# The end of a hybrid decoder layer: the down bias as one product of 96 stacked rows, biases behind projections, the last expert rows from a buffer of their own, tile 0's expert rows in two halves

## The chip, the cores and the metric

The kernel runs on one core of a Trainium2 chip. The core has five engines that run side by side and wait for each other by semaphores: TensorE (PE, matrix products into the PSUM banks), VectorE (DVE) and ScalarE (ACT), which work elementwise on SBUF and PSUM, GpSimd (POOL) and SyncE (SP), which here mostly issue DMA transfers. Each engine works through its own list of instructions in order. The metric is device microseconds (us) of one execution.

## The reference

One layer of a decoder for 512 prompt rows and 8 sample rows (520 tokens, 1024 columns, all float32). After two mixers and their output projection follows a mixture of experts, top 4 of 32, and then what this change is about:

```
h = h + moe(rmsnorm(h))          # moe: sum over 4 experts e of  gate_e * (swiglu(x @ w_gu[e] + b_gu[e]) @ w_dn[e] + b_dn[e])
gate = sigmoid(rmsnorm(h, g_ple) @ w_ple_gate)          # 1024 x 1024
h = h + gate * (p @ w_ple_proj)                         # p: 256 columns a token
y = rmsnorm(h, g_final)
```

The bias b_dn is not added block by block. Since the gates of a token are known, sum_e gate_e * b_dn[e] is a product of a [tokens x 32] table of gates with the [32 x 1024] biases: the "down bias" of the kernel.

## The kernel before, in words

Precision is kept by splitting. A float32 operand x is stored as a high part x_hi, which is x rounded to the type F32R, and a low part x - x_hi; a product is hi*hi + hi*lo + lo*hi, three matmuls in F32R (`product`, line 73). ACT makes the high parts, DVE the low ones. Transposes and the down bias use plain float32 matmuls.

Tokens go in five tiles: four of 128 rows and tile 4 with the 8 sample rows. The expert blocks (128 routed rows each; nb of them) run in a loop before the stretch of the change; a block's result is copied from PSUM to `y_sb` by ACT (`y_out`, line 1246) and scattered by POOL to a DRAM table `expert_rows` at slot numbers that POOL loads first (`store`, line 947). `y_out` of a block waits until the store of the block before has read `y_sb`.

The end, by engine, with the order written out by hand (there is no planner):

- SP loads, in its list order: gains, the sample's embedding input, the gate matrix w_ple_gate in two column halves w = 0, 1, w_ple_proj, the prompt's embedding input, `b_down` (32 x 1024), the last block's four down weight pieces (`down(nb - 1)`), `gain_f` (the final gain, copied to 128 partitions), and `h_in` (the rows of h). When all rows are stored (`y_stored`), it loads `y_in`, the four expert rows of each token, tile by tile into two buffers in turn; tile 0 in two transfers, experts 0, 1 and experts 2, 3. At the end it stores the output tiles.
- PE: `turn_inputs(t)` transposes tile t's gates and embedding inputs; `down_bias(t)` is the bias product, into banks 4 and 5; `project(t)` the product with w_ple_proj, 12 matmuls into banks 6 and 7; `turn_f(t)` transposes h of a tile, 8 transposes; `gate_product(t, w)` is the product with half w of the gate matrix, 24 matmuls for tiles 0 to 3 and 16 for tile 4 (`sample_product`).
- ACT: `inputs(t)` copies the turned gates to `gT` and makes the high part of the embedding inputs; `gate_hi(w, chunks)` scales chunks of the gate matrix by g_ple into its high part, 8 chunks for each w; `embedding(t)` copies a projection out of PSUM; `f_hi(t)` is the high part of the turned h; `norm_in(t)`, `gates_out(t)`, `norm_out(t)` are the norms and the sigmoid.
- DVE: `inputs(t)` and `f_lo(t)` low parts; `split_gate(w, chunks)` the low part of the gate matrix; `add_bias(t)` adds the bias product to h; `add_experts(t)` adds the four expert rows times their gates, four dependent operations of [rows x 1024]; `embed(t)` and `norm_out(t)` finish a tile.

Each product needs its bank to be free again: `down_bias(t)` waits for `add_bias(t - 1)` and `project(t)` for `embedding(t - 1)`. `turn_f(t)` waits for `add_experts(t)`. After the setup all four engines run a loop over the tiles t = 0 to 4: on PE gate_product(t, 0), turn_f(t + 1), gate_product(t, 1); on DVE f_lo(t + 1), add_experts(t + 2), embed(t), norm_out(t); on ACT f_hi(t + 1), gates_out(t), norm_in(t + 2), norm_out(t).

The orders of the setup before, as the lists stand (lines 2535, 1388 and 1957 on):

```
PE   turn_inputs 0 1, down(nb-1), down_bias 0, turn_inputs 2 3, project 0, down_bias 1, turn_inputs 4, project 1,
     down_bias 2, project 2, down_bias 3, project 3, turn_f 0, down_bias 4, project 4, then the loop
ACT  inputs 0 1, y_out(nb-2), wp_hi, gate_hi(0: 8 chunks), gate_hi(1: 4), y_out(nb-1), inputs 2 3, gate_hi(1: 4),
     embedding 0, inputs 4, embedding 1 2 3, f_hi 0, norm_in 0, embedding 4, norm_in 1, then the loop
DVE  inputs 0 1, wp_lo, split_gate(0: 8), add_bias 0, inputs 2 3, split_gate(1: 4), add_bias 1, split_gate(1: 4), inputs 4,
     add_bias 2, add_experts 0, add_bias 3, f_lo 0, norm_in 0, add_bias 4, add_experts 1, then the loop
```

Of the kernel before, what the change touches and what calls it, by code (L numbers as in the profile page):

```python
# [28 lines left out]
P = 128  # L29
# [65 lines left out]
def hybrid_layer(nc, x_prompt, x_sample, cache_k, cache_v, p_prompt, p_sample, g_mix, w_in, ln_v_g,  # L95
# [21 lines left out]
    TOPK = 4  # L117
# [541 lines left out]
    gT = [scratch(f"gT_{i}", [E, P]) for i in range(NT)]  # L659
# [18 lines left out]
    def gate_banks(t, R):  # L678
        return two_banks(4 * (t % 2), R)

# [7 lines left out]
    with nc.Block() as block:  # L688
        @block.sync
        def _(sp):  # L690
# [122 lines left out]
            sp.dma_start(y_in[0][:, 0:2, :], y_by_token[0:P, 0:2, :]).then_inc(y_first_landed, 16)  # L813
            sp.dma_start(y_in[0][:, 2:TOPK, :], y_by_token[0:P, 2:TOPK, :]).then_inc(y_in_landed[0], 16)
            for t in range(1, TILES):
                if t >= 2:
                    sp.wait_ge(moe_ready, t - 1)
                sp.dma_start(y_in[t % 2][0:ROWS[t]], rows_of(y_by_token, t)).then_inc(y_in_landed[t % 2], 16)
            for t in range(TILES):
                sp.wait_ge(y_final, t + 1)  # L820
                sp.dma_start(tokens(y_p, y_s, t), h_in[0:ROWS[t], t, :]).then_inc(out_stored, 16)
            sp.wait_ge(out_stored, 16 * TILES)
        @block.gpsimd
        def _(pool):
# [140 lines left out]
            with pool.Fori(2, nb - 1) as b:  # L965
                bias(b + 1)
                fetch(b + 2)
                store(b - 1)
            store(nb - 2)
            store(nb - 1)  # L970

        @block.scalar
        def _(act):
# [340 lines left out]
            def inputs(t):  # L1314
# [7 lines left out]
                nc.scalar.activation(gT[i][:, 0:R], b[0:E, 0:R], ACT.Copy)  # L1322
# [3 lines left out]
            def embedding(t):  # L1326
                R = ROWS[t]
                act.wait_ge(ple_proj_done, t + 1)
                nc.scalar.activation(emb[0:R, t, :], two_banks(6, R), ACT.Copy).then_inc(emb_ready, 1)

            def norm_in(t):
                R = ROWS[t]
                act.wait_ge(moe_ready, t + 1)
# [7 lines left out]
            def f_hi(t):  # L1341
                R = ROWS[t]
                act.wait_ge(fT_banked, t + 1)
                if t >= 2:
                    act.wait_ge(ple_gate_done, 2 * (t - 1))
                for j in range(2):
# [31 lines left out]
            def gate_hi(w, chunks):  # L1378

                if w == 0:  # L1380
                    act.wait_ge(gain_landed, 80)
# [23 lines left out]
            norm_in(0)  # L1405
            embedding(4)
# [14 lines left out]
        def _(dve):  # L1421
# [465 lines left out]
            def add_bias(t):  # L1887
# [4 lines left out]
                mine(nc.vector.tensor_tensor(h_in[0:R, t, :], h_in[0:R, t, :], two_banks(4, R), ALU.add), h_biased)  # L1892

            def add_experts(t):

                R = ROWS[t]
                h = h_in[0:R, t, :]
                for k in range(TOPK):
                    if k == 0 and t == 0:
                        dve.wait_ge(y_first_landed, 32)  # L1900
                    elif k == 0 or (k == 2 and t == 0):
                        dve.wait_ge(y_in_landed[t % 2], 16 * (t // 2 + 1))
                    mine.settle()
                    mine(nc.vector.scalar_tensor_tensor(h, y_in[t % 2][0:R, k, :], gates[0:R, t, k:k + 1], h, ALU.mult, ALU.add),
                         moe_ready if k == TOPK - 1 else None)
# [6 lines left out]
            def f_lo(t):  # L1912
                R = ROWS[t]
                dve.wait_ge(fT_hi_ready, t + 1)
                if t >= 2:
                    dve.wait_ge(ple_gate_done, 2 * (t - 1))
                for j in range(2):
# [31 lines left out]
            def split_gate(w, chunks):  # L1949

                dve.wait_ge(wg_hi_ready, w + 1 + chunks.stop // HALFK if w else 2)
# [39 lines left out]
        def _(pe):  # L1991
# [495 lines left out]
            def project(t):  # L2487

                pe.wait_ge(pT_lo_ready, t + 1)
                if t == 0:  # L2490
                    pe.wait_ge(wg_lo_ready, 1)
                else:
                    pe.wait_ge(emb_ready, t)
                for w in range(2):
                    last = product(nc, bank[:, 6 + w, :], lambda c: pT_hi[t % NT][:, c, :], lambda c: pT_lo[t % NT][:, c, :],
# [4 lines left out]
            def turn_f(t):  # L2500
                R = ROWS[t]
                pe.wait_ge(moe_ready, t + 1)
# [3 lines left out]
                else:  # L2506
                    pe.wait_ge(fT_hi_ready, t)
                    pe.wait_ge(fT_lo_ready, t)
                for c in range(KC):
# [4 lines left out]
            def gate_product(t, w):  # L2514
                if w == 0:
# [81 lines left out]
```

## Time and profile before

| | us |
|---|---|
| median of 3 runs (1481.0 to 1481.45) | 1481.04 |
| the profiled execution | 1480.58 |
| its span | 1479.0 |
| PE busy in the span | 1430.0 (97%) |
| DVE busy | 1240.6 (84%) |
| ACT busy | 1040.3 (70%) |
| POOL busy | 201.9 (14%) |

The span is the part of the execution that the profile shows, from the first to the last instruction; 1.58 us lie around it. An engine is busy while one of its instructions runs. Matmuls overlap in PE's pipeline, so its busy share is higher than its share of useful work. Times in the rows count from the start of the span. The mean granted TensorE clock is 0.984 of full speed, which is 2.4 GHz; the other level is half of it, 1.2 GHz.

### The profile page before, as it was taken

What the parts mean: (1) busy time and instruction counts of PE and PEld (TensorE: products, weight loads), DVE (VectorE), ACT (ScalarE), POOL (GpSimd) and SP (SyncE); (2) the same over time, 40 slices, a digit from 0 to 9 for tenths busy, and PEclk for the clock granted to TensorE, in tenths of its full rate; (3) what the DMA queues carried; (4) which work ended last, traced back from release to release, by engine and by line L of the source; (5) the groups of instructions that cost most, each with busy time, mean ns of one, the idle gap of its engine ahead of it and who ended that gap; (6) DMA issues with size and microseconds to landing.
All of it is one profiled execution on the core that took longest, in us unless ns stands there. A gap on an engine that the chain in (4) does not pass through costs nothing.

```text
span 1479.0 us, 21078 instructions
## 1 busy us (share of the span) xinstructions
PE 1430.0 (97%) x6853; PEld 1166.6 (79%) x6853; DVE 1240.6 (84%) x1060; ACT 1040.3 (70%) x979; POOL 201.9 (14%) x270
## 2 busy tenths in 40 slices
PE   6999895999999999999999999999999999999997
PEld 6778684788888888888888888888888888888675
DVE  5347846999899899999999998989989989999876
ACT  5477513677777777777777777777777777777755
POOL 3200024211111111111111111111111111110000
PEclk9999997999999999999999999999999999999999
DMA  8113415899999999999999999999999999998641
GB/s 306 53 67 105 182 76 196 333 413 401 383 376 373 374 376 372 378 380 368 374 377 367 371 377 370 374 373 374 378 374 379 372 372 379 368 377 292 238 159 44
DMA packets 109065, 465.89 MB, mean 315 GB/s; under 512 B 19450, under 2 KB 25090, under 8 KB 76266
## 3 DMA queue, kind: packets, MB, share of 16 engines
q1 hardware_dynamic: 93978, 446.03, 79.8%
q0 software_dynamic: 14912, 18.94, 3.7%
q10 hardware_dynamic: 144, 0.52, 0.1%
q8 instruction: 18, 0.29, 0.1%
q14 instruction: 13, 0.11, 0.0%
HBM read 457.50 MB, written 24.96 MB: 326 GB/s over the span
## 4 chain that ended last, share of the span: by engine, by line
PE 91%; DVE 4%; ACT 2%; DMA 1%; issue 1%; DVEq 0%; ACTq 0%; SPq 0%; POOLq 0%
PE bank L2393 32%; PE bank L2396 16%; PE bank L2414 15%; PE bank L78 10%; PE bank L2419 8%; PE bank L2361 2%; PE bank L2372 2%; PE bank L90 1%; PE bank L2384 1%; PE bank L2088 1%; DMA w_slot<-in_w_dn 1%; PE bank L2298 1%; PE bank L2483 1%; DMA xg<-hn_rows,idx_in 0%; PE bank L2057 0%
## 5 line engine op out<-in xcount | busy, mean ns | idle before, releaser
L1715 DVE TENSOR_TENSOR pair_lo<-w_slot,pair_hi 128x2048 fp32r<-128x2048 f32 x384 | 870.4, 2288 | 100.3 <-ACT pair_hi L1223 100.2
L1223 ACT ACTIVATE pair_hi<-w_slot 128x2048 fp32r<-128x2048 f32 x384 | 737.3, 1922 | 237.2 <-PE bank L2396 168.2
L2393 PE MATMUL bank<-pair_hi,xg_hi 128*128 128x512 f32 x992 | 270.6, 395 | 1.8 <-issue 1.8
L2393 PE MATMUL bank<-pair_hi,xg_lo 128*128 128x512 f32 x992 | 266.6, 391 | 0.0
L2396 PE MATMUL bank<-pair_lo,xg_hi 128*128 128x512 f32 x992 | 265.8, 390 | 0.0
L2393 PEld LDWEIGHTS bank<-pair_hi,xg_hi 128*128 128x128 f32 x992 | 184.2, 188 | 46.8 <-issue 9.7
L2393 PEld LDWEIGHTS bank<-pair_hi,xg_lo 128*128 128x128 f32 x992 | 186.8, 188 | 39.6
L2396 PEld LDWEIGHTS bank<-pair_lo,xg_hi 128*128 128x128 f32 x992 | 186.5, 188 | 39.4
L2414 PE MATMUL bank<-pair_hi,aT_hi 128*128 128x512 f32 x496 | 135.6, 395 | 0.0
L2419 PE MATMUL bank<-pair_lo,aT_hi 128*128 128x512 f32 x496 | 132.8, 390 | 0.0
L2414 PE MATMUL bank<-pair_hi,aT_lo 128*128 128x512 f32 x496 | 132.6, 389 | 0.0
L2414 PEld LDWEIGHTS bank<-pair_hi,aT_lo 128*128 128x128 f32 x496 | 93.1, 188 | 19.5
L2419 PEld LDWEIGHTS bank<-pair_lo,aT_hi 128*128 128x128 f32 x496 | 93.1, 188 | 19.3
L2414 PEld LDWEIGHTS bank<-pair_hi,aT_hi 128*128 128x128 f32 x496 | 90.8, 188 | 17.2
L945 POOL DMA_DIRECT2D bias_sb<-bias_rows x62 | 35.8, 581 | 281.2 <-issue 251.0
L78 PE MATMUL bank<-half_hi,xT_hi 128*128 128x512 f32 (+1 forms) x176 | 70.6, 401 | 3.6 <-DVE xT_lo L1637 1.7
L937 POOL DMA_INDIRECT xg<-hn_rows,idx_in x32 | 36.1, 1128 | 264.8 <-PE bank L2361 233.8
L954 POOL DMA_INDIRECT expert_rows<-y_sb,idx_out x32 | 41.7, 1304 | 198.2 <-DMA idx_out<-slot_table 144.5
L78 PE MATMUL bank<-half_hi,xT_lo 128*128 128x512 f32 (+1 forms) x176 | 66.9, 380 | 0.0
L78 PE MATMUL bank<-half_lo,xT_hi 128*128 128x512 f32 (+1 forms) x176 | 66.8, 380 | 0.0
L1244 ACT ACTIVATE gate_sb<-bank 128x512 f32<-128x512 f32 x64 | 34.8, 596 | 27.7 <-PE bank L2396 27.7
L949 POOL DMA_DIRECT2D idx_out<-slot_table x32 | 18.2, 570 | 224.2 <-DMA xg<-hn_rows,idx_in 212.2
(364 smaller groups left out, 1500.6 us busy)
## 6 DMA issues: line engine op xcount, KB each, us to landing
w_slot<-in_w_gu SPq DMA_DIRECT2D x256, 1024.0 KB, 7.1
w_slot<-in_w_dn SPq DMA_DIRECT2D x128, 1024.0 KB, 7.1
raw<-in_w_in SPq DMA_DIRECT2D x3, 2048.0 KB, 14.8
y_in<-expert_rows SPq DMA_DIRECT2D x3, 2048.0 KB, 11.0
raw<-in_w_o SPq DMA_DIRECT2D x2, 2048.0 KB, 20.4
raw<-in_w_ple_gate SPq DMA_DIRECT2D x2, 2048.0 KB, 12.2
uq<-in_x_prompt SPq DMA_DIRECT2D x4, 512.0 KB, 8.3
x_rows<-in_x_prompt SPq DMA_DIRECT2D x4, 512.0 KB, 6.4
```

The lines of the kernel that those rows point to most:

```text
L78: last = nc.tensor.matmul(out, a(cx), b[:, cw, 0:cols], start=start and i == 0 and j == 0, stop=stop and i == len(chunks) - 1 and j == 2)
L937: pool.indirect_dma_start(xg[:], None, hn_rows, bass.IndirectOffsetOnAxis(idx_in[:, 0:1], 0), bounds_check=last_token, oob_is_err=False).t ...
L945: pool.dma_start(bias_sb[part:P:32, :].bitcast(F32), bias_rows[part, :, e, :]).then_inc(bias_landed, 16)
L954: pool.indirect_dma_start(expert_rows, bass.IndirectOffsetOnAxis(idx_out[:, 1:2], 0), y_sb[:], None, bounds_check=last_row, oob_is_err=Fal ...
L1223: nc.scalar.activation(pair_hi[pair(b, k)][:], w_slot[k + down][:], ACT.Copy).then_inc(hi_ready, 1)
L1244: nc.scalar.activation(gate_sb[:, p * CB:(p + 1) * CB], bank[:, p, :], ACT.Gelu_apprx_sigmoid).then_inc(gate_ready, 1)
L1715: mine(nc.vector.tensor_tensor(pair_lo[pair(b, k)][:], w_slot[k + down][:], pair_hi[pair(b, k)][:].bitcast(F32), ALU.subtract), lo_ready)
L2361: last = nc.tensor.transpose(bank[:, 6 + c // 4, (c % 4) * P:(c % 4 + 1) * P], xg[:, c * P:(c + 1) * P], ident[:])
L2393: nc.tensor.matmul(bank[:, n, :], x[:, c, :], w_hi[:, n * CB:(n + 1) * CB], start=False, stop=False)
L2396: last = nc.tensor.matmul(bank[:, n, :], x_high[:, c, :], w_lo[:, n * CB:(n + 1) * CB], start=False, stop=c == KC - 1)
L2414: nc.tensor.matmul(bank[:, first_bank + s, :], a[:, 2 * j + i, :], w_hi[:, i * D + s * CB:i * D + (s + 1) * CB], start=j == 0 and i == 0 a ...
L2419: last = nc.tensor.matmul(bank[:, first_bank + s, :], aT[0][:, 2 * j + i, :], w_lo[:, i * D + s * CB:i * D + (s + 1) * CB], start=False, s ...
```

## The change

- The biases are loaded three times, into partitions 0 to 31, 32 to 63 and 64 to 95 of `b_down`, behind the last block's down weights. ACT copies all 96 rows to F32R (`b_parts`), and DVE turns the third group into the low part. The gates' table `gT` gets three groups as well: high, low, high. So one F32R matmul over 96 rows gives hi*hi + lo*hi + hi*lo.
- `down_bias(t)` for t = 1 to 4 stands behind later projections on PE, and the product for tile 4 goes to banks 6 and 7; on DVE `add_bias` 2, 3 and 4 stand behind `add_experts` 0, 1 and, for 4, in the loop. Projections of odd tiles go to banks 0 and 1 (`emb_bank`).
- The last block's result goes to `y_last` (the memory of `xg`) instead of `y_sb`, and its slot numbers are loaded into `idx_in` ahead of the store before.
- Tile 0's expert rows are loaded by column halves of all four experts, added by halves, and turned, copied and multiplied by halves of four chunks; `gate_product(0, 1)`'s second half stands behind `turn_f(1)`.
- `gain_f` moves to the place of `b_down` and is loaded behind `y_in` of tile 1. ACT's last four chunks of the second gate half move behind `embedding(1)`.

The diff, without the address and helper lines that the text above says:

```diff
-    b_down = at("b_down", [E, D], F32, RAW + 5 * HALF_B + NT * PLE * 4)
+    b_down = at("b_down", [3 * E, D], F32, RAW + 5 * HALF_B + NT * PLE * 4)
+    b_parts = at("b_parts", [3 * E, D], F32R, BIAS)
+    SECOND, THIRD = slice(E, 2 * E), slice(2 * E, 3 * E)
+    y_last = xg
...
-    gain_f = at("gain_f", [P, D], F32, BIAS)
+    gain_f = at("gain_f", [P, D], F32, RAW + 5 * HALF_B + NT * PLE * 4)
...
+    def emb_bank(t):
+        return 0 if t % 2 else 6
...
+    def after(t, part=None):
+        return 1 if part == 0 else t + 2
...
-            sp.dma_start(b_down[:], b_dn[0]).then_inc(b_down_landed, 16)
...
-            sp.dma_start(gain_f[:], g_final.rearrange("(o d) -> o d", o=1).to_broadcast([P, D])).then_inc(gain_landed, 16)
+            for i in range(3):
+                sp.dma_start(b_down[i * E:(i + 1) * E, :], b_dn[0]).then_inc(b_down_landed, 16)
...
-            sp.dma_start(y_in[0][:, 0:2, :], y_by_token[0:P, 0:2, :]).then_inc(y_first_landed, 16)
-            sp.dma_start(y_in[0][:, 2:TOPK, :], y_by_token[0:P, 2:TOPK, :]).then_inc(y_in_landed[0], 16)
+            sp.dma_start(y_in[0][:, :, COLS[0]], y_by_token[0:P, :, COLS[0]]).then_inc(y_first_landed, 16)
+            sp.dma_start(y_in[0][:, :, COLS[1]], y_by_token[0:P, :, COLS[1]]).then_inc(y_in_landed[0], 16)
...
+                if t == 1:
+                    sp.wait_ge(wg_lo_ready, 2)
+                    sp.dma_start(gain_f[:], g_final.rearrange("(o d) -> o d", o=1).to_broadcast([P, D])).then_inc(gain_landed, 16)
...
+            pool.dma_start(idx_in[:], slot_table[bass.ds((nb - 1) * P, P), :]).then_inc(idx_in_landed, 16)
...
-            store(nb - 1)
+            pool.wait_ge(idx_in_landed, 16 * (nb + 1))
+            pool.wait_ge(y_ready, nb)
+            pool.sem_inc(indices_seen, 1)
+            pool.indirect_dma_start(expert_rows, bass.IndirectOffsetOnAxis(idx_in[:, 1:2], 0), y_last[:], None,
+                                    bounds_check=last_row, oob_is_err=False).then_inc(y_stored, 16)
+            pool.wait_ge(y_stored, 16 * nb)
...
-                nc.scalar.activation(gT[i][:, 0:R], b[0:E, 0:R], ACT.Copy)
+                nc.scalar.activation(gT[i][0:E, 0:R], b[0:E, 0:R], ACT.Copy)
+                nc.scalar.activation(gT[i][THIRD, 0:R], b[0:E, 0:R], ACT.Copy)
...
-            gate_hi(0, range(KC))
-            gate_hi(1, range(HALFK))
-            y_out(nb - 1, piece(nb, 3) + 1, 0)
+            act.wait_ge(half_used, piece(nb - 1, 0) + 1)
+            act.wait_ge(b_down_landed, 48)
+            nc.scalar.activation(b_parts[:], b_down[:], ACT.Copy).then_inc(wg_hi_ready, 1)
+            gate_hi(0, range(HALFK))
+            gate_hi(0, range(HALFK, KC))
+            act.wait_ge(half_used, piece(nb, 3) + 1)
+            act.wait_ge(xg_landed, 16 * (nb + 1))
+            for s in range(2):
+                last_y = nc.scalar.activation(y_last[:, s * CB:(s + 1) * CB], bank[:, s, :], ACT.Copy)
+            last_y.then_inc(y_ready, 1)
...
-            gate_hi(1, range(HALFK, KC))
+            gate_hi(1, range(HALFK))
...
+            gate_hi(1, range(HALFK, KC))
...
-            f_hi(0)
+            f_hi(0, 0)
+            embedding(4)
+            f_hi(0, 1)
...
-            embedding(4)
...
+                nc.vector.tensor_tensor(gT[i][SECOND, 0:R], bank[0:E, 2 + t % 2, 0:R], gT[i][0:E, 0:R].bitcast(F32), ALU.subtract)
...
+                for part in parts(t):
+                    cols = slice(0, D) if part is None else COLS[part]
...
+                    for k in range(TOPK):
+                        mine.settle()
+                        mine(nc.vector.scalar_tensor_tensor(h, y_in[t % 2][0:R, k, cols], gates[0:R, t, k:k + 1], h, ALU.mult, ALU.add),
+                             moe_ready if k == TOPK - 1 else None)
...
-            split_gate(0, range(KC))
-            add_bias(0)
+            dve.wait_ge(wg_hi_ready, 2)
+            mine(nc.vector.tensor_tensor(b_parts[THIRD, :], b_down[THIRD, :], b_parts[THIRD, :].bitcast(F32), ALU.subtract), wg_lo_ready)
+            split_gate(0, range(HALFK))
+            split_gate(0, range(HALFK, KC))
...
+            add_bias(0)
...
+            inputs(4)
+            split_gate(1, range(HALFK, KC))
...
-            split_gate(1, range(HALFK, KC))
-            inputs(4)
+            add_experts(0)
+            f_lo(0, 0)
+            f_lo(0, 1)
...
-            add_experts(0)
+            norm_in(0)
+            add_experts(1)
...
-            f_lo(0)
-            norm_in(0)
-            add_bias(4)
-            add_experts(1)
...
+                if t == 0:
+                    add_bias(NT)
...
-                pe.wait_ge(turned_read, t + 1)
+                pe.wait_ge(pT_lo_ready, t + 1)
...
-                    pe.wait_ge(b_down_landed, 16)
+                    pe.wait_ge(wg_lo_ready, 2)
...
+                elif t < NT:
+                    pe.wait_ge(h_biased, t)
...
-                    pe.wait_ge(h_biased, t)
+                    pe.wait_ge(emb_ready, TILES)
...
-                    last = nc.tensor.matmul(bank[0:ROWS[t], 4 + j, :], gT[t % NT][:, 0:ROWS[t]], b_down[:, j * CB:(j + 1) * CB],
+                    last = nc.tensor.matmul(bank[0:ROWS[t], (6 if t == NT else 4) + j, :], gT[t % NT][:, 0:ROWS[t]], b_parts[:, j * CB:(j + 1) * CB],
...
+                elif t == 1:
+                    pe.wait_ge(y_ready, nb)
...
-                    pe.wait_ge(emb_ready, t)
+                    pe.wait_ge(emb_ready, t - 1)
...
+            def gate_product(t, w, part=None):
+                if t == 0 or w == 0:
+                    pe.wait_ge(fT_hi_ready, after(t, part))
+                    pe.wait_ge(fT_lo_ready, after(t, part))
+                if t == 0:
+                    pe.wait_ge(emb_ready, NT)
+                    pe.wait_ge(wg_lo_ready, 2 * w + 3 + part)
+                elif w == 0:
+                    if t == 1:
+                        pe.wait_ge(h_biased, NT)
...
-            down_bias(1)
...
+            project(2)
+            down_bias(1)
+            project(3)
+            turn_f(0, 0)
+            project(4)
...
-            project(2)
+            turn_f(0, 1)
+            gate_product(0, 0, 0)
+            gate_product(0, 1, 0)
+            gate_product(0, 0, 1)
...
-            project(3)
-            turn_f(0)
+            turn_f(1)
...
-            project(4)
-            for t in range(TILES):
+            gate_product(0, 1, 1)
+            for t in range(1, TILES):
```

The orders of the setup after the change:

```
PE   turn_inputs 0 1, down(nb-1), down_bias 0, turn_inputs 2 3, project 0, turn_inputs 4, project 1, project 2, down_bias 1,
     project 3, turn_f 0 (half 0), project 4, down_bias 2, turn_f 0 (half 1), gate_product(0, 0) chunks 0-3,
     gate_product(0, 1) chunks 0-3, gate_product(0, 0) chunks 4-7, down_bias 3, turn_f 1, down_bias 4,
     gate_product(0, 1) chunks 4-7, then the loop from tile 1
ACT  inputs 0 1, y_out(nb-2), wp_hi, b_parts, gate_hi(0: 4), gate_hi(0: 4), last rows to y_last, inputs 2 3, gate_hi(1: 4),
     embedding 0, inputs 4, embedding 1, gate_hi(1: 4), embedding 2 3, f_hi 0 (half 0), embedding 4, f_hi 0 (half 1),
     norm_in 0 1, then the loop
DVE  inputs 0 1, wp_lo, third group of b_parts, split_gate(0: 4), split_gate(0: 4), inputs 2 3, add_bias 0, split_gate(1: 4),
     inputs 4, split_gate(1: 4), add_bias 1, add_experts 0 (halves 0, 1), f_lo 0 (halves 0, 1), add_bias 2, norm_in 0,
     add_experts 1, add_bias 3, then the loop with add_bias 4 behind f_lo 1
```

## Rows read from the trace of the kernel before

**Rows 1.** The page, chain that ended last: share of the span by engine.

```profile
PE 91%; DVE 4%; ACT 2%; DMA 1%; issue 1%; DVEq 0%; ACTq 0%; SPq 0%; POOLq 0%
```

**Rows 2.** The same chain in order of time: start, duration (us), what.

```profile
1362.04 8.71 DMA w_slot<-in_w_dn
...
1387.71 1.91 PE bank L2483 x4
...
1390.38 2.76 PE bank L78 x12
...
1460.99 7.44 PE bank L90 x32
```

**Rows 3.** Timeline of PE: start, duration, engine, line, operation, count, idle before.

```profile
1407.72 1.04 PE L2510 MATMUL bank<-ident,h_in 128*128 128x128 f32 x8
...
1449.12 0.39 PE L78 MATMUL bank<-wg_hi,fT_hi 128*128 128x512 f32 x1
```

**Rows 4.** Timeline of ACT.

```profile
1389.09 1.08 ACT L1252 ACTIVATE y_sb<-bank 128x512 f32<-128x512 f32 x2 [0.26 <-DMA expert_rows<-y_sb,idx_out]
...
1390.95 2.54 ACT L1385 ACTIVATE wg_hi<-raw,gain_pT 128x512 fp32r<-128x512 f32 x4
...
1398.19 1.02 ACT L1329 ACTIVATE emb<-bank 128x1024 f32<-128x1024 f32 x1 [2.73 <-PE bank L78]
...
1409.79 1.07 ACT L1337 ACTIVATE squares<-h_in 128x1024 f32<-128x1024 f32 x1
...
1420.44 1.07 ACT L1347 ACTIVATE fT_hi<-bank 128x512 fp32r<-128x512 f32 x2
```

**Rows 5.** Timeline of DVE.

```profile
1391.72 1.21 DVE L1892 TENSOR_TENSOR h_in<-h_in,bank 128x1024 f32<-128x1024 f32 x1
...
1393.52 2.72 DVE L1953 SCALAR_TENSOR_TENSOR wg_lo<-raw,gain_pT,wg_hi 128x512 fp32r<-128x512 f32 x4
...
1412.49 0.16 DVE L1910 RECIPROCAL f_stat<-f_stat 128x1 f32<-128x1 f32 x1 [1.26 <-ACT f_stat L1339]
...
1413.87 5.25 DVE L1904 SCALAR_TENSOR_TENSOR h_in<-y_in,gates,h_in 128x1024 f32<-128x1024 f32 x4
...
1423.00 5.25 DVE L1904 SCALAR_TENSOR_TENSOR h_in<-y_in,gates,h_in 128x1024 f32<-128x1024 f32 x4
...
1433.97 1.27 DVE L1918 TENSOR_TENSOR fT_lo<-bank,fT_hi 128x512 fp32r<-128x512 f32 x2
...
1446.27 1.27 DVE L1918 TENSOR_TENSOR fT_lo<-bank,fT_hi 128x512 fp32r<-128x512 f32 x2
```

**Rows 6.** Timelines of POOL and SP; DMA issues from 1320 (size each, us to landing).

```profile
1389.72 0.55 POOL L949 DMA_DIRECT2D idx_out<-slot_table  x1 [8.15 <-DMA expert_rows<-y_sb,idx_out]
1392.49 1.01 POOL L954 DMA_INDIRECT expert_rows<-y_sb,idx_out  x1 [2.22 <-DMA idx_out<-slot_table]
...
1395.75 0.37 SPq L813 DMA_DIRECT2D y_in<-expert_rows  x1
...
y_in<-expert_rows SPq DMA_DIRECT2D x2, 1024.0 KB, 5.5
...
b_down<-in_b_dn SPq DMA_DIRECT2D x1, 128.0 KB, 12.9
```

**Rows 7.** PE by windows: stretch, length, busy (instructions), granted clock, DMA share, GB/s.

```profile
71.00:72.00 1.00, 0.06 (x1) 1.00 0.10 30
73.00:74.00 1.00, 1.00 (x8) 0.60 0.14 38
76.00:77.00 1.00, 1.00 (x5) 0.69 0.07 22
240.00:245.00 5.00, 4.26 (x32) 0.50 0.97 395
1375.00:1376.00 1.00, 0.41 (x4) 1.00 0.44 176
1472.00:1473.00 1.00, 0.00 (x0) 0.83 0.94 381
```

More of the change, by code:

```diff
@@ L658, in hybrid_layer @@
     o = BIAS + D * 4 + PLE * 4
-    gT = [scratch(f"gT_{i}", [E, P]) for i in range(NT)]
+    gT = [scratch(f"gT_{i}", [3 * E, P], F32R) for i in range(NT)]
     f_stat = scratch("f_stat", [P, 8 * TILES])
@@ L1328, in embedding @@
                 act.wait_ge(ple_proj_done, t + 1)
-                nc.scalar.activation(emb[0:R, t, :], two_banks(6, R), ACT.Copy).then_inc(emb_ready, 1)
+                nc.scalar.activation(emb[0:R, t, :], two_banks(emb_bank(t), R), ACT.Copy).then_inc(emb_ready, 1)
             def norm_in(t):
                 R = ROWS[t]
-                act.wait_ge(moe_ready, t + 1)
+                act.wait_ge(moe_ready, after(t))
                 st = f_stat[0:R, 8 * t:8 * t + 8]
@@ L1339, in norm_in, with f_hi @@
                 mine(nc.scalar.activation(st[:, 0:1], st[:, 0:1], ACT.Sqrt, scale=1.0 / D, bias=EPS), f_ss)
-            def f_hi(t):
+            def f_hi(t, part=None):
                 R = ROWS[t]
-                act.wait_ge(fT_banked, t + 1)
+                act.wait_ge(fT_banked, after(t, part))
                 if t >= 2:
                     act.wait_ge(ple_gate_done, 2 * (t - 1))
-                for j in range(2):
+                for j in range(2) if part is None else (part,):
                     last = nc.scalar.activation(turned_end(t, j, 0),
@@ L1891, in add_bias @@
                 dve.wait_ge(bdn_done, t + 1)
-                mine(nc.vector.tensor_tensor(h_in[0:R, t, :], h_in[0:R, t, :], two_banks(4, R), ALU.add), h_biased)
+                mine(nc.vector.tensor_tensor(h_in[0:R, t, :], h_in[0:R, t, :], two_banks(6 if t == NT else 4, R), ALU.add), h_biased)
             def add_experts(t):
                 R = ROWS[t]
-                h = h_in[0:R, t, :]
-                for k in range(TOPK):
-                    if k == 0 and t == 0:
+                for part in parts(t):
+                    cols = slice(0, D) if part is None else COLS[part]
+                    h = h_in[0:R, t, cols]
+                    if part == 0:
                         dve.wait_ge(y_first_landed, 32)
-                    elif k == 0 or (k == 2 and t == 0):
+                    else:
                         dve.wait_ge(y_in_landed[t % 2], 16 * (t // 2 + 1))
-                    mine.settle()
-                    mine(nc.vector.scalar_tensor_tensor(h, y_in[t % 2][0:R, k, :], gates[0:R, t, k:k + 1], h, ALU.mult, ALU.add),
-                         moe_ready if k == TOPK - 1 else None)
+                    for k in range(TOPK):
+                        mine.settle()
+                        mine(nc.vector.scalar_tensor_tensor(h, y_in[t % 2][0:R, k, cols], gates[0:R, t, k:k + 1], h, ALU.mult, ALU.add),
+                             moe_ready if k == TOPK - 1 else None)
             def norm_in(t):
@@ L1910, in norm_in, with f_lo @@
                 mine(nc.vector.reciprocal(st[:, 1:2], st[:, 0:1]), f_rstd)
-            def f_lo(t):
+            def f_lo(t, part=None):
                 R = ROWS[t]
-                dve.wait_ge(fT_hi_ready, t + 1)
+                dve.wait_ge(fT_hi_ready, after(t, part))
                 if t >= 2:
                     dve.wait_ge(ple_gate_done, 2 * (t - 1))
-                for j in range(2):
+                for j in range(2) if part is None else (part,):
                     last = nc.vector.tensor_tensor(turned_end(t, j, 1),
@@ L2498, in project, with turn_f @@
                 last.then_inc(ple_proj_done, 1)
-            def turn_f(t):
+            def turn_f(t, part=None):
                 R = ROWS[t]
-                pe.wait_ge(moe_ready, t + 1)
+                pe.wait_ge(moe_ready, after(t, part))
                 if t == 0:
@@ L2506, in turn_f @@
                 else:
-                    pe.wait_ge(fT_hi_ready, t)
-                    pe.wait_ge(fT_lo_ready, t)
-                for c in range(KC):
+                    pe.wait_ge(fT_hi_ready, after(t - 1))
+                    pe.wait_ge(fT_lo_ready, after(t - 1))
+                for c in range(KC) if part is None else half_of(part):
                     last = nc.tensor.transpose(bank[:, 2 + c // 4, (c % 4) * R:(c % 4 + 1) * R],
@@ L2512, in turn_f, with half_of @@
                 last.then_inc(fT_banked, 1)
[L2514 to L2521 removed]
+            def half_of(part):
+                return range(part * HALFK, (part + 1) * HALFK)
+            def gate_product(t, w, part=None):
[8 more added lines that the diff above has]
+                        pe.wait_ge(h_biased, NT)
                     else:
                         pe.wait_ge(sg_ready, t - 1)
[L2524 to L2526 removed]
+                chunks = [(k, k) for k in (range(KC) if part is None else half_of(part))]
+                start, stop = part != 1, part != 0
                 if t < NT:
                     last = product(nc, bank[:, 4 * (t % 2) + w, :], lambda c: fT_hi[t % 2][:, c, :], lambda c: fT_lo[t % 2][:, c, :],
[L2529 removed]
+                                   wg_hi[w], wg_lo[w], chunks, CB, start, stop)
                 else:
                     last = sample_product(nc, bank[:, 4 * (t % 2) + w, :], sfT, wg_hi[w], wg_lo[w],
[L2532 to L2533 removed]
+                                          chunks, CB, start, stop)
+                if stop:
+                    last.then_inc(ple_gate_done, 1)
             turn_inputs(0)
```

23 lines of the change are left out of this document (7 added, 16 removed).

## The prediction

> **What bounds the kernel now.** I read the chain of waits first. TensorE (PE) holds 91% of the span [rows 1], and in the stretch that the change touches the chain in order of time is PE nearly throughout: the last expert block's down product ends at 1387.71, a down bias takes 1.91 us, a projection 2.76 us, and PE's last product ends at 1468.43 [rows 2]. After that comes a tail on VectorE (DVE) and ScalarE (ACT), of fixed length, so an earlier end of PE is an earlier end of the kernel by as much. Five down biases stand on PE, 5 x 1.91 = 9.6 us.
>
> Then the timelines of PE, DVE and ACT side by side, because a bound is worth only its distance to the next one. Here that distance is small. In the last loop over tiles DVE and ACT repeat every 1446.27 - 1433.97 = 12.30 us [rows 5], while PE needs per tile two gate products of 24 matmuls and eight transposes: 48 x 0.23 + 0.8 = about 11.8 us (0.23 = 2.76/12 [rows 2]; transposes [rows 3]). PE leads only because it started late. Tile 3's low half (DVE, 1446.27 + 1.27 = 1447.54 [rows 5]) is wanted at 1449.12 by PE [rows 3]: 1.6 us of slack. So a PE that arrives earlier by more than this waits for DVE, and what matters is when DVE's loop starts: the experts' sum of tile 2 at 1423.00 [rows 5].
>
> **The change, part by part.** I walk the new order along the engines, from the end of the down product at 1387.71.
>
> *Bias product.* Each of the 5 products was 4 slow passes (1.91 us). It becomes two matmuls of 512 columns over 96 rows in the split type. No such shape is in the trace; the nearest is the projection's matmul at 0.23. Lower bound 0.46, upper the old 1.91; I take 0.5, as element type and columns are the projection's. PE sheds 5 x 1.4 = 7.0 us.
>
> *Its inputs.* ACT gets one [96 x 1024] copy (0.9 to 1.1, from 1.02 and 1.07 for 128 x 1024 [rows 4]) and a small copy per tile; DVE one [32 x 1024] subtraction (about 1.2, as 1.21 [rows 5]) and five of 128 columns (0.1 to 0.4 each, below the 0.68 of the split's 512 [rows 5]). I cost them at nothing, because of a wait that follows: ACT now turns the last four chunks of the second gate matrix only behind embedding 1, and DVE's split of them stands behind that. DVE comes there some 3 us early. Without that cover they cost about 3 us. The three bias loads are issued where the final gain's was, from 1369.8; even at the old load's 12.9 us [rows 6] they land at 1382.7, when ACT wants them at 1381.7, and that 1 us is under the same cover.
>
> *The path.* PE: 1387.71 + 0.5 bias + 0.76 two input turns (1389.62 to 1390.38 [rows 2]) + 2.76 projection 0 + 0.2 turn of tile 4 + 2.86 projection 1 = 1394.8. ACT: embedding 1.02, then four chunks 2.54 [rows 4]: 1398.4. DVE: their split 2.72 [rows 5], 1401.1; bias of tile 1 1.21, 1402.3; then tile 0's experts in column halves. Half-width operations are in the split's row, 0.68 each; with the gap between dependent ones 0.70, bounds 0.66 and 0.75: 2.8 a half. First half 1405.1, second 1407.9.
>
> *PE waits.* It has projections 2 and 3 and a bias left from 1394.8 (2 x 2.86 + 0.5): done at 1401.0, and the turn of tile 0's first half must wait till 1405.1. **A stall of 4 us opens where there was none** (before, PE reached that turn only at 1407.72, without a wait [rows 3]). Queued behind it: projection 4, embedding 4 (ACT), the second half's turn, its copy and subtraction. 1405.1 + 0.5 turn + 2.86 projection 4 + 1.02 embedding 4 = 1409.6; second-half copy and subtraction 0.6 + 0.7: 1410.9. ACT's squares start at 1410.2, and the reciprocal follows 1412.49 - 1409.79 = 2.70 later [rows 4, 5]: 1412.9. Experts of tile 1, 5.25, to 1418.3; squares, root and copy of tile 1 until 1420.7 (the copy began 1.3 after the experts' end before, 1420.44 against 1419.12, and takes 1.07 [rows 4, 5]), low part 1.3, the tile-4 bias now here 1.2: **tile 2's experts begin at 1423.25, against 1423.00**. DVE's loop is not earlier at all; it is 0.25 later.
>
> *PE's end.* PE itself passes the gate products of tile 0 early, then waits for DVE in the loop. Tile 3's low half is ready at 1447.54 + 0.25 = 1447.8 and PE starts on it at 1447.85 instead of 1449.12; from there to 1468.43 it was without gaps: -1.25 us. That is what the 7 us come to.
>
> *Last rows from their own buffer, slot numbers fetched early, halves of tile 0.* The store of the last rows no longer fetches its indices at the end: the store before it is seen done at 1389.09 [rows 4], POOL's next transfer then began at 1389.72, and the last store can go out there, at about 1389.8, instead of 1392.49; the load of tile 0 follows at 1393.1 instead of 1395.75 [rows 6]. The wait of the last copy for the buffer was 0.26 us [rows 4]. The first half lands 5.5 us after issue [rows 6], 1398.6; DVE asks at 1402.3. Even at the old issue time it would land at 1401.25. Worth 0 now; it is 3.7 us of cover, gone only if a half of rows cut in two takes 9.2 us to land instead of 5.5.
>
> *Loads moved behind the down weights.* The weights on the chain took 8.71 us to land [rows 2], behind a full queue. 128 KB fewer ahead of them: 0 to 0.35 us (128 KB at the 381 GB/s of a stretch with the DMA engines 0.94 busy [rows 7]); I take 0.25, for the whole end.
>
> *The clock.* After a PE wait of under 2 us the granted clock fell to half: from 71 to 72 PE was busy 0.06, the clock is 0.60 from 73 to 74 and 0.69 from 76 to 77 [rows 7], that is half from 73.2 to 76.6. After PE's last product (1468.43) it fell at 1472.7 [rows 7]. A stall of 4 us should bring it down as well, to 1.2 GHz, and what PE then does slowly (turn, projection 4, bias, turn, 4.2 us of work) is all on the path above. 3.4 us at half lose 1.7. If the fall comes inside the wait, part costs nothing (1.1 left); if it is held for a second such stretch, up to 2.7. I take 1.7, the row with dense work behind the wait. In the Trainium skill, the page TensorE: Matmul & The Clock Gate, section HAM oscillation, says that a long wait sends PE back to half speed and that a shorter one does not; by its rule the wait near 71 would have cost nothing, which the trace contradicts, and a new stall that came out at 2 us would leave this term at 0, against 1.7 by the row.
>
> **Sum.** -1.25 - 0.25 + 1.7 = +0.2 us. The profiled execution took 1480.58 (span 1479.0 and 1.58 around it); the median is 1481.04, 0.46 above it, and the difference is carried over: 1481.2.
>
> **Rivals.**
> *The clock holds.* Then the sum is -1.5: 1479.5. For it: from 1375 to 1376 PE was busy 0.41 and the clock stayed at 1.00 [rows 7]; against: the fall at 73.2 after a wait half as long as the new one. Chance 0.17.
> *PE stays the bound.* Its 7.0 us come through: 1474.0. It needs DVE's loop to begin about 6 us earlier than I find. For it: the chain names PE 91%; against: the period of 12.30 and DVE's order, in which the split stands ahead of the experts. With part of it, 1476 to 1478. Chance 0.08.
> *The low clock lasts* (the other side). From 240 to 245 PE was busy 4.26 of 5 us and the clock at half throughout [rows 7]. If it stays from 1405 through tile 0's gate products, each us at half loses 0.5 on a path that nothing covers: -1.5 + 0.5 n. From n = 9 us on the kernel is slower by over 3; with 10, 1484.5 with the gates' share. For it: that row; against: around it PE had gaps, and behind this stall it has none. Chance 0.10.
> *The product doesn't get faster* (96 rows cost 1.91 as 32 did). Then the biases of tiles 0, 2 and 3, all on the new path, add about 3.8, and with the clock 1485. For it only that the shape is not in the trace. Chance 0.03.
>
> **Numbers.** The forecast has 0.62, between 1480 and 1482.3. What this kernel's measurement can tell is 0.2%, 3.0 us. Faster than that: the PE rival and a tail of the holding clock, 0.08 + 0.03 = 0.11. Slower: most of the lasting clock 0.08, the product 0.03, 0.02 of the forecast: 0.13. The rest, 0.76, is no difference. The range takes in the holding clock with half-width operations at 0.66 (1478.6) and most of the long low clock (1483.5).
>
> **What would show it.** Right: bias products of about 0.5 us; PE idle 3 to 4 us ahead of the first half turn of tile 0, released by DVE's experts; the granted clock at half from about 1403 to 1409; DVE's second-matrix split waiting some 3 us for ACT; tile 2's experts at 1423 to 1425 of the span; tile 0's rows landed 3 us before use. Wrong: no such wait on PE, or PE's last product before 1465; DVE waiting for the rows' load; the half clock past 1412.

## The result, and the profile after

| | before | after |
|---|---|---|
| median of 9 runs each (us) | 1481.44 | 1484.74 |
| profiled execution / its span | 1480.58 / 1479.0 | 1484.3 / 1482.7 |
| end length: first matmul of the last down product to the end of the span | 102.46 | 107.78 |

The ratio after to before is 1.0023 (95% interval 1.0013 to 1.0034): slower by 3.4 us, 1.9 to 5.0. The forecast was 1481.2 with no measurable difference, the range ended at 1483.5; the time lies above it. Executions reach the last down product at different times (1373.29 to 1379.07 over all the kernels here), so I compare the end length, and in it places by their distance from that first matmul (1376.54 before, 1374.92 after).

Busy time and the chain, from the page of the changed kernel:

```profile
PE 1424.1 (96%) x6843; PEld 1165.4 (79%) x6843; DVE 1244.3 (84%) x1070; ACT 1043.0 (70%) x985; POOL 199.3 (13%) x270
...
PE 90%; DVE 5%; ACT 3%; DMA 2%; issue 1%; DVEq 0%; ACTq 0%; SPq 0%; POOLq 0%
```

PE is busy for 6 us less, and in the chain PE holds one per cent less than before, DVE, ACT and DMA one more each [rows 1]: PE's saving is there, and the end is longer all the same. Timeline of PE after (columns as in [rows 3]; the bracket is idle time and its releaser):

```profile
1374.92 1.18 PE L2455 MATMUL bank<-pair_hi,xg_hi 128*128 128x512 f32 x4 [0.88 <-DVE xg_lo L1831]
...
1385.92 0.63 PE L2526 MATMUL bank<-b_parts,gT 96*128 96x512 f32 x2
...
1391.77 0.16 PE L2510 MATMUL bank<-ident,gate_table 8*32 8x8 f32 x1 [1.80 <-DVE pT_lo L1917]
...
1407.30 1.12 PE L2555 MATMUL bank<-ident,h_in 128*128 128x128 f32 x4 [4.72 <-DVE h_in L1940]
```

Two waits where before there was none. The second, 4.72 us at the first half turn of tile 0, was forecast (4 us). The first, 1.80 us at `turn_inputs(4)`, was not. The granted clock after each, by windows of PE (columns as in [rows 7]):

```profile
1392.00:1393.00 1.00, 1.00 (x5) 0.90 0.44 180
1393.00:1396.00 3.00, 3.00 (x9) 0.50 0.34 94
1396.00:1397.00 1.00, 1.00 (x5) 0.90 0.87 252
1406.00:1407.00 1.00, 0.00 (x0) 0.72 1.03 410
1407.00:1413.00 6.00, 5.71 (x16) 0.50 0.33 109
1413.00:1414.00 1.00, 1.00 (x7) 0.86 0.86 336
```

It is at half (1.2 GHz) from 1392.8 to 1396.2 and again from 1406.4 to 1413.3, the second time from 0.9 us before the wait ended. The chain shows what runs in these stretches, projections 1 and 4 (a projection at full clock: 2.76 us [rows 2]; projection 1 of e2 below took 2.96), and PE's last group, which is as long as before:

```profile
1392.06 4.56 PE bank L78 x12
...
1408.41 5.08 PE bank L78 x12
...
1464.70 7.44 PE bank L90 x32
```

DVE after:

```profile
1384.23 1.22 DVE L1998 TENSOR_TENSOR b_parts<-b_down,b_parts 32x1024 fp32r<-32x1024 f32 x1
1385.48 5.39 DVE L1989 SCALAR_TENSOR_TENSOR wg_lo<-raw,gain_pT,wg_hi 128x512 fp32r<-128x512 f32 x8
1390.90 0.28 DVE L1916 TENSOR_TENSOR gT<-bank,gT 32x128 fp32r<-32x128 f32 x1
1391.20 0.42 DVE L1917 TENSOR_TENSOR pT_lo<-bank,pT_hi 128x256 fp32r<-128x256 f32 x1
...
1400.15 2.74 DVE L1989 SCALAR_TENSOR_TENSOR wg_lo<-raw,gain_pT,wg_hi 128x512 fp32r<-128x512 f32 x4 [3.63 <-ACT wg_hi L1409]
...
1404.12 6.33 DVE L1940 SCALAR_TENSOR_TENSOR h_in<-y_in,gates,h_in 128x512 f32<-128x512 f32 x8
...
1417.87 5.24 DVE L1940 SCALAR_TENSOR_TENSOR h_in<-y_in,gates,h_in 128x1024 f32<-128x1024 f32 x4
...
1428.11 5.25 DVE L1940 SCALAR_TENSOR_TENSOR h_in<-y_in,gates,h_in 128x1024 f32<-128x1024 f32 x4
...
1439.05 1.27 DVE L1954 TENSOR_TENSOR fT_lo<-bank,fT_hi 128x512 fp32r<-128x512 f32 x2
...
1451.35 1.27 DVE L1954 TENSOR_TENSOR fT_lo<-bank,fT_hi 128x512 fp32r<-128x512 f32 x2
```

The first four rows are the first wait: tile 2's inputs (low parts of gates and embedding) stand behind the subtraction for b_parts and the split of eight chunks, without a gap, and PE's turn at 1391.77 needs the bank that they read until 1391.62. The fifth is the cover I counted on, 3.63 us. Tile 2's experts, from which DVE's loop runs, begin 53.19 after the first matmul; before it was 46.46 [rows 5], so DVE's loop is 6.73 later. The loop's own period is as before, 1451.35 - 1439.05 = 12.30. How the first wait goes on over ACT:

```profile
1396.64 1.03 ACT L1353 ACTIVATE emb<-bank 128x1024 f32<-128x1024 f32 x1 [2.56 <-PE bank L78]
1397.57 2.55 ACT L1409 ACTIVATE wg_hi<-raw,gain_pT 128x512 fp32r<-128x512 f32 x4
...
1413.51 1.01 ACT L1353 ACTIVATE emb<-bank 8x1024 f32<-8x1024 f32 x1 [4.47 <-PE bank L78]
```

Embedding 1 waits 2.56 us for the slow projection 1, and the four chunks stand behind it; DVE's split, its bias and tile 0's experts follow.

### The profile page after: what moved, and what is told of

It is laid out like the page before. It is cut to its first block, busy times and chain, and to the rows that moved or that the text cites. A ratio compares the mean times of both kernels' runs of the same rounds, so it can differ in the third digit from the quotient of the medians.

```text
span 1482.7 us, 21087 instructions
## 1 busy us (share of the span) xinstructions
PE 1424.1 (96%) x6843; PEld 1165.4 (79%) x6843; DVE 1244.3 (84%) x1070; ACT 1043.0 (70%) x985; POOL 199.3 (13%) x270
## 4 chain that ended last, share of the span: by engine, by line
PE 90%; DVE 5%; ACT 3%; DMA 2%; issue 1%; DVEq 0%; ACTq 0%; SPq 0%; POOLq 0%
PE bank L2434 32%; PE bank L2437 16%; PE bank L2455 15%; PE bank L78 10%; PE bank L2460 7%; PE bank L2402 2%; PE bank L2413 2%; PE bank L90 1%; DVE h_in L1940 1%; PE bank L2425 1%; PE bank L2129 1%; DMA xg<-hn_rows,idx_in 1%; PE bank L2339 1%; DVE wg_lo L1989 1%; DMA w_slot<-in_w_dn 1%
## 5 line engine op out<-in xcount | busy, mean ns | idle before, releaser
L971 POOL DMA_INDIRECT expert_rows<-y_sb,idx_out x31 | 37.5, 1210 | 198.6 <-DMA idx_out<-slot_table 138.6
```

Of the source, the lines that this page charges most:

```text
L971: pool.indirect_dma_start(expert_rows, bass.IndirectOffsetOnAxis(idx_out[:, 1:2], 0), y_sb[:], None, bounds_check=last_row, oob_is_err=Fal ...
```

## The experiments

The end length comes from one profiled execution each; ratios are to the kernel before, on the same chip, with 95% intervals.

**Does the clock cost what the rows suggest? (e1, e2.)** Matmuls whose result nobody reads fill PE's two waits; nothing else of the changed kernel is touched. e2 has the first fill alone.

```diff
             project(0)
+            fill(7, 0, (y_ready, nb))        # e1 and e2
             turn_inputs(4)
...
             project(3)
+            fill(18, 6, (emb_ready, 3))      # e1 only
             turn_f(0, 0)
```

> The changed kernel with matmuls that nobody reads put into its two new waits of TensorE (7 ahead of the turn of tile 4's inputs, 18 ahead of the first half turn of tile 0), so that TensorE is busy there and the clock has no reason to fall. I call end length the time from the first matmul of the last down product to the end of the span: 102.5 us before, 107.8 in the changed kernel. Theory (the clock): both falls vanish, projection 1 takes 2.8 us instead of 4.56 and turn plus projection 4 take 3.4 instead of 6.2; the end length falls by 4.4 to 103.4 and the kernel is at 0.999 to 1.001 of before. Rival (order on VectorE): what counts is when VectorE and ScalarE get through their lists; TensorE's slow stretches are hidden, the end length stays at 107 to 108 and the ratio at 1.0023.

> As the run with both waits filled, but only the first wait (7 matmuls ahead of the turn of tile 4's inputs). Clock theory: the first fall alone goes, projection 1 is back at 2.8 us, the second wait stays at about 4.7 us and the clock falls there: end length 106.0, ratio 1.001. Rival (order on VectorE): 107 to 108, as with both filled.

Measured: e1 end 103.33, ratio 0.9993 (0.9981 to 1.0004); e2 end 105.41, ratio 1.0010 (0.9997 to 1.0023). PE of e1, then windows of e1:

```profile
1404.80 4.24 PE L2563 MATMUL bank<-wp_hi,pT_hi 128*128 128x512 f32 x18
...
1409.70 0.66 PE L2555 MATMUL bank<-ident,h_in 128*128 128x128 f32 x4 [0.65 <-DVE h_in L1940]
```

```profile
1394.00:1396.00 2.00, 1.94 (x12) 1.00 0.00 0
1408.00:1414.00 6.00, 5.35 (x28) 1.00 0.81 312
```

Windows of e2:

```profile
1392.00:1396.00 4.00, 3.99 (x20) 1.00 0.17 64
1405.00:1412.00 7.00, 4.74 (x13) 0.51 0.70 272
```

PE does more work here and the end is shorter, because the clock holds. By these ends the first fall costs 107.78 - 105.41 = 2.37 us, the second 105.41 - 103.33 = 2.08: 4.45 together. With no fall the end is still 0.87 longer than before: the waits, filled or not, take all the products' saving.

These are single executions. Over all the timed ones, the mean granted clock is 0.982 of full speed in the changed kernel, e2, e3, e5 and e6, which all leave a wait of over 4 us open, and 0.984 to 0.985 in the kernel before, e1, e4, e7, e8 and e9: the fall at the long wait is not one of the profiles alone. For the first fall the means show nothing (0.982 with that wait filled, in e2, and without), and the ratios of e2 and of the changed kernel overlap in their intervals.

**Is the first wait DVE's order? (e3.)** Tiles 2 and 3's inputs go ahead of the second half of the split.

```diff
             split_gate(0, range(HALFK))
-            split_gate(0, range(HALFK, KC))
             inputs(2)
             inputs(3)
+            split_gate(0, range(HALFK, KC))
```

> The changed kernel, with VectorE's inputs(2) and inputs(3) ahead of the second half of the split of the first gate half. TensorE's first wait (1.80 us, for these inputs) should shrink to under 0.5 us. Theory: with it the first fall of the clock goes too, so the wait and the slow projection 1 are both won: end length 104.4, ratio 1.000. Rival (the inputs are not what TensorE waits for, or the split that is now later takes their place): the embedding's high part and the split come later by the same 1.5 us, end length 106.5 to 107.8, ratio 1.001 to 1.0025.

Measured: end 104.41, ratio 1.0003 (0.9993 to 1.0014). PE of e3:

```profile
1391.38 0.16 PE L2510 MATMUL bank<-ident,gate_table 8*32 8x8 f32 x1 [0.73 <-ACT pT_hi L1347]
...
1405.91 1.12 PE L2555 MATMUL bank<-ident,h_in 128*128 128x128 f32 x4 [4.89 <-DVE h_in L1940]
```

Windows of e3:

```profile
1405.00:1406.00 1.00, 0.09 (x1) 0.65 1.02 406
1406.00:1407.00 1.00, 1.00 (x5) 0.50 1.04 414
...
1408.00:1409.00 1.00, 1.00 (x4) 0.64 0.31 111
```

The first wait shrinks to 0.73 (under 0.5 expected), now released by ACT, and the clock doesn't fall there; so the wait was DVE's order. The second stays. The end is 3.37 us shorter, but not all of that can be put down to the swap: tile 0's experts begin 1.95 earlier (27.25 against 29.20 after the first matmul), and the rest lies behind them, where the second stretch at half was 3.4 us long in this execution instead of 6.8. DVE's cover is used up: its second split starts at 1398.78 without a wait.

**Is the second wait ACT's order? (e4.)** All eight chunks of the second gate matrix go ahead of embedding 0, so that DVE's split waits for no projection.

```diff
             gate_hi(1, range(HALFK))
+            gate_hi(1, range(HALFK, KC))
             embedding(0)
             inputs(4)
             embedding(1)
-            gate_hi(1, range(HALFK, KC))
```

> The changed kernel, with ScalarE's last four chunks of the second gate half ahead of embedding 0 instead of behind embedding 1 (as the kernel before had them). VectorE's wait of 3.6 us for them goes, so tile 0's experts begin 2 to 3 us earlier and TensorE's second wait shrinks from 4.7 to 2 us or less. Theory (the second wait and its clock are set by this order): end length 103.5 to 105, ratio 1.000 to 1.001. Rival (the path goes through TensorE's first wait and the slow projection 1, and embedding 0 behind the chunks holds projection 2 back): end length 107 to 108, ratio 1.002.

Measured: end 101.75, ratio 0.9980 (0.9967 to 0.9993), faster than both kernels and shorter than expected. PE of e4, then DVE:

```profile
1390.58 0.16 PE L2510 MATMUL bank<-ident,gate_table 8*32 8x8 f32 x1 [1.57 <-DVE pT_lo L1917]
1395.07 0.47 PE L78 MATMUL bank<-wp_hi,pT_hi 128*128 128x512 f32 x1 [1.25 <-ACT emb L1353]
1403.07 0.66 PE L2555 MATMUL bank<-ident,h_in 128*128 128x128 f32 x4 [1.77 <-DVE h_in L1940]
```

```profile
1403.51 3.12 DVE L1940 SCALAR_TENSOR_TENSOR h_in<-y_in,gates,h_in 128x512 f32<-128x512 f32 x4 [0.49 <-DMA y_in<-expert_rows]
```

The second wait fell to 1.77, three waits of 1.25 to 1.77 remain, and after none of them did the clock fall in this execution; that it held after the first, too, is part of the shorter end. What the rival named is there, projection 2 waits for embedding 0, but for 1.25 us only. Now that DVE asks for the rows 3.25 us earlier (25.95 against 29.20 after the first matmul), it waits 0.49 for their second half: from here on their earlier load may be worth something, which was not tried.

**Does the bias product pay by itself? (e5.)** The kernel before with the 96-row product, its copies and its loads, all orders and the rest as before.

```diff
-nc.tensor.matmul(..., gT[t % NT][:, 0:ROWS[t]], b_down[:, ...])      # 32 rows, float32
+nc.tensor.matmul(..., gT[t % NT][:, 0:ROWS[t]], b_parts[:, ...])     # 96 rows, F32R
```

> The kernel before with the 96-row bias product alone (its three loads, its copies and subtractions, the final gain loaded later), in the old orders on all engines, with the old store and whole expert rows. Theory (VectorE's and ScalarE's lists set the end, TensorE only as long as it is late): the new small operations push VectorE's experts of tile 0 some 2.5 us later, TensorE comes 5 us earlier to the turn of tile 0 and waits there 6 us or more, its clock falls: end length (first matmul of the last down product to the end of the span) 103 to 106 against 102.5 before, ratio 1.0005 to 1.0025. Rival (TensorE is the bound, the 7 us it sheds come through): 95.5 to 97, ratio 0.9955.

Measured: end 105.61, ratio 1.0016 (1.0007 to 1.0025). PE of e5, then its windows:

```profile
1392.47 1.19 PE L2495 MATMUL bank<-b_parts,gT 96*128 96x512 f32 x2 [4.13 <-DVE h_in L1902]
...
1419.04 1.09 PE L2522 MATMUL bank<-ident,h_in 128*128 128x128 f32 x8 [1.65 <-DVE h_in L1914]
```

```profile
1391.00:1392.00 1.00, 0.00 (x0) 0.96 0.00 0
1392.00:1398.00 6.00, 5.22 (x14) 0.50 0.54 188
```

PE, 1.4 us a product faster, waits 4.13 us for DVE's first bias and then works at half clock. The end is as long as expected, the place is not: the wait of 6 us or more at the turn of tile 0 did not come (PE reaches it at 1407.59 without one). The faster product alone, with its copies and loads, makes the kernel slower.

**Are the last rows' buffer and store of any worth? (e6.)** The changed kernel with the old store and the old result copy.

```diff
-            pool.indirect_dma_start(expert_rows, ..., y_last[:], ...)
+            store(nb - 1)                      # and ACT: y_out(nb - 1, piece(nb, 3) + 1, 0)
```

> The changed kernel with the last rows stored as before: into the buffer of the block before, slot numbers loaded only after that block's store. The rows then come 2.5 to 3 us later. Theory (the rows are ready well before VectorE asks for them): nothing moves, end length 107 to 108.5, ratio 1.002. Rival (the load of the rows is what the experts of tile 0 wait for): 110 to 111, ratio 1.004.

Measured: end 105.93, ratio 1.0023 (1.0012 to 1.0034). PE of e6:

```profile
1390.80 0.16 PE L2500 MATMUL bank<-ident,gate_table 8*32 8x8 f32 x1 [1.66 <-DVE pT_lo L1907]
1404.76 1.11 PE L2545 MATMUL bank<-ident,h_in 128*128 128x128 f32 x4 [4.74 <-DVE h_in L1930]
```

DVE waits for no rows, and the ratio is that of the changed kernel. The end is 1.85 us shorter than in the changed kernel; in this execution the clock held after the 1.66 us, and tile 0's experts begin 1.67 earlier (27.53 against 29.20).

**Can tile 0's part be shortened further? (e7, e8, e9.)** e7 is e4 with DVE's bias of tile 2 ahead of the second half's low part and the reciprocal behind tile 1's experts; e8 adds six unread matmuls to the first wait; e9 is e8 and puts the bias of tile 3 and the turn of tile 1 one step earlier on PE.

```diff
 DVE         f_lo(0, 0)
+            add_bias(2)
             f_lo(0, 1)
-            add_bias(2)
-            norm_in(0)
             add_experts(1)
+            norm_in(0)
 PE (e8, e9) project(0)
+            fill(6, 0, (y_ready, nb))
             turn_inputs(4)
 PE (e9)     gate_product(0, 0, 0)
+            down_bias(3)
             gate_product(0, 1, 0)
+            turn_f(1)
             gate_product(0, 0, 1)
-            down_bias(3)
-            turn_f(1)
             down_bias(4)
```

> The changed kernel with the last four chunks ahead of embedding 0, and on VectorE the bias of tile 2 ahead of the second half's low part, and tile 0's reciprocal behind tile 1's experts, so that these experts don't wait for ScalarE's norm. With the chunks alone the end length was 101.75. Theory (the end is set by when VectorE's loop begins): tile 1's experts begin 1.5 to 2 us earlier, end length 100 to 100.3, ratio 0.9965 to 0.9975. Rival (TensorE's first wait and its products are by now the bound): 101.5 to 102, ratio 0.998.

> The run before with 6 matmuls that nobody reads in TensorE's first wait (1.57 us with the chunks moved). Clock theory: in executions in which the clock falls there it now holds, so the median is 0.5 to 1.5 us lower than without them while the profile's end length stays at 100 to 100.3 if the clock held in both. Rival (that wait is too short to lower the clock, or the slow stretch is hidden): no difference.

> Theory (with the shorter way to the end of tile 4's rows, VectorE's wait of 1.84 us for the bias of tile 3 and the later turn of tile 1 hold the loop back): with that bias product and the turn of tile 1 each one step earlier on TensorE, the experts of tile 2 start 1.3 to 1.8 us earlier against the last product of the down projection than in e8, the end is 99.3 to 99.9 us long and the ratio to before is 0.9970 to 0.9980. Rival (TensorE now waits over 1 us at the turn of tile 1 instead, or the loop behind is bound elsewhere): end 101 us, ratio 0.998.

Measured: e7 end 101.6, ratio 0.9983 (0.9974 to 0.9992); e8 101.1, 0.9984 (0.9975 to 0.9993); e9 100.86, 0.9977 (0.9963 to 0.9991). All three missed their expected length, and the numbers of e7 and e9 are those that their rivals gave. DVE of e7, then of e9:

```profile
1409.57 5.25 DVE L1940 SCALAR_TENSOR_TENSOR h_in<-y_in,gates,h_in 128x1024 f32<-128x1024 f32 x4
...
1416.73 1.22 DVE L1926 TENSOR_TENSOR h_in<-h_in,bank 128x1024 f32<-128x1024 f32 x1 [1.84 <-PE bank L2526]
```

```profile
1419.41 1.29 DVE L1954 TENSOR_TENSOR fT_lo<-bank,fT_hi 128x512 fp32r<-128x512 f32 x2 [1.30 <-ACT fT_hi L1371]
1421.31 1.21 DVE L1926 TENSOR_TENSOR h_in<-h_in,bank 8x1024 f32<-8x1024 f32 x1 [0.61 <-PE bank L2526]
```

In e7 tile 1's experts came 1.67 us earlier than in e4 (35.27 against 36.94 after the first matmul), and 1.84 went into a new wait for the bias of tile 3. This in spite of the clock, which fell in e7 after a first wait of 1.78 us; e8's fill held it, and its end is 0.5 shorter. e9 removed the wait for tile 3's bias, and the next two waits grew, that for ACT from 0.85 in e8 to 1.30, that for PE from none to 0.61: tile 2's experts gained 0.33 us of the 1.3 to 1.8 expected. The ratios of e4, e7, e8 and e9 can't be told apart, and the effect of e8's fill on the median (0.5 to 1.5 us expected) was not seen.

## Why the prediction was wrong

**The step that failed** is "Its inputs": "I cost them at nothing, because of a wait that follows". The wait is there (3.63 us), but it covers only what DVE does for its own split. I had not listed who else reads what stands in that queue. PE's `turn_inputs(4)` waits for tile 2's inputs, which stand behind DVE's b_parts subtraction (1.22) and eight chunks (5.39), whose high parts come behind ACT's b_parts copy (1.06). The durations were within my bounds (0.28 for each of DVE's four small subtractions of 32 x 128, 0.4 at most); their place was not looked at. Without the new operations, I estimate from these rows, the bank would have been free at 1391.62 - 1.22 - 0.28 = 1390.1, and PE stood there from 1389.97: nearly all of the wait is the term put at nothing. Hence a wait of 1.80 us, and after it a clock fall of which the prediction knew nothing.

Against the plan's times (the clock's 1.7 is not in them), counted from the end of the down product, 1387.71 before and 1385.92 after:

| | planned | after | late |
|---|---|---|---|
| tile 0's experts begin | 1402.3 - 1387.71 = 14.6 | 18.2 | 3.6 |
| first half turn of tile 0 | 17.4 | 21.4 | 4.0 |
| embedding 4 begins | 20.9 | 27.6 | 6.7 |
| tile 2's experts begin | 35.5 | 42.2 | 6.7 |

The 3.6 are the first wait (1.80) and projection 1 at half clock (4.56 against the 2.86 of the plan, 1.70), with 0.1 of small steps; 0.35 more are the halves; 2.7 are the second clock fall. Together 6.65, of which 1.7 was in the forecast: 4.95 more than forecast. The end was to grow by -1.25 + 1.7 = 0.45 and grew by 5.32, 4.87 more. The fills divide the two falls a little otherwise than the rows (2.37 and 2.08 against 1.70 and 2.7), with about the same sum, because the second stretch at half was as long in e2 (6.8 us) but fell on 4.7 us of PE's work there, and on 6.0 in the changed kernel.

Point by point:
- *Bias product*: right. 0.47 from the first product to the next instruction (1385.92 to 1386.39), 0.5 taken.
- *PE's 7.0 us don't come through*: right, and e1 and e5 show it apart from the clock.
- *Halves*: 0.79 a step (6.33 / 8) against 0.70, bounds 0.66 to 0.75, so outside them. A whole-width step takes 1.31 (5.25 / 4): half the columns cost 0.60 of it, not 0.53.
- *The stall of 4 us*: right, 4.72, with its releaser.
- *The clock*: right that it falls at this stall, 1.7 taken, 2.08 measured by the fill and 2.7 by the rows, at the upper end of its bounds of 1.1 to 2.7. The stretch at half was 6.8 us instead of 3.4 (in e3 it was 3.4); part of it lay inside the wait. "The half clock past 1412" was named as a sign of error, and it came.
- *PE's end*: right. The plan says that the end moves with tile 2's experts, less 1.25 + 0.25 = 1.5 us of PE's slack. In the nine kernels with the new order (e5, in the old one, is held at the turn of tile 1 instead):

| | tile 2's experts against before | end against before | difference |
|---|---|---|---|
| after | +6.73 | +5.32 | 1.41 |
| e6 | +4.87 | +3.47 | 1.40 |
| e2 | +4.37 | +2.95 | 1.42 |
| e3 | +3.33 | +1.95 | 1.38 |
| e1 | +2.21 | +0.87 | 1.34 |
| e4 | +0.73 | -0.71 | 1.44 |
| e7 | +0.54 | -0.86 | 1.40 |
| e8 | +0.05 | -1.36 | 1.41 |
| e9 | -0.28 | -1.60 | 1.32 |

  So the whole of PE's saving is worth 1.4 us here, and every microsecond ahead of tile 2's experts counts in full.
- *Rows' load*: right that both are worth nothing in the changed kernel (e6), not in its times. From the end of the down product the last store went out 3.6 us later (2.1 planned) and the load 7.4 (5.4 planned), and the first half took 6.5 us to land instead of 5.5. It didn't show, because DVE asked 3.6 us later than planned as well.
- *The rivals*: "The low clock lasts" gave 1484.5, near the measured 1484.74, by another mechanism: it needed 9 us and more at half in one stretch, and there were two separate stretches, of 3.4 and 6.8 us, the first behind a wait that the rival didn't know. That its number is near is luck.

The Trainium skill (page TensorE: Matmul & The Clock Gate, section HAM oscillation) lets only a long wait bring the clock down; here a wait of 1.80 us was followed by a fall, as near 71 of the kernel before [rows 7], and the measurement decides. Such a fall is partly chance, as the last section shows.

**Open.** The ratios of the ten kernels lie on average 1.4 us below what the end length alone gives (from 0 for e6 to 2.2 for e4). 0.25 were forecast ahead of the end, from the bias loads behind the down weights. Whether the rest is in that stretch, or the one profiled execution of before has an end shorter than most, was not tried; the mechanism above is that of the profiled executions, and the ratios carry its order, not every part of its size.

## What to carry to other kernels

Before a cost is put under a later wait of the same engine, list every reader of what stands in front of that wait; each of them has its own slack. A saving on the engine that leads is worth only the distance to the next one, here 1.4 of 7 us, and opens waits that cost PE its clock: the order of the other two engines' setup has to be mended with it (e4: one line moved, the ratio to before from 1.0023 to 0.9980). A change in a phase with waits is compared best at one place behind them, here the start of tile 2's experts.

## What the runs showed of the hardware

- PE's clock fell after waits of 1.80 us (after) and 1.78 us (e7) and did not after 1.57 (e4), 1.66 (e6) and 1.77 (e4, the last one). The same wait goes either way: the one near 71 is 1.79 us long in all eleven traces, and the clock fell behind it in seven (before, e1, e2, e3, e6, e8, e9) and held in four (after, e4, e5, e7). In the waits filled with unread matmuls it stayed at 2.4 GHz (e1, e2, e8).
- In the stall of 4.72 us the clock fell only 0.9 us before its end, so most of the stretch at half, 6.0 of 6.8 us, fell on work. In e2, at a stall of 4.74, it was 4.7 of 6.8, and in e3, at 4.89, 2.8 of 3.4: the price of one stall differs between executions.
- A dependent elementwise step of 128 x 512 takes 0.79 us where 128 x 1024 takes 1.31, and a PSUM subtraction of 32 x 128 takes 0.28: small DVE operations cost more than their share of columns.
